# Loading down-projection weights during the up phase, with the output loop split by halves of the columns

**Profiler page.** The page is one execution under the profiler, slowest core; times in us unless marked ns, Lnnn a source line. Parts: engine busy times, 40 slices in busy tenths (PEclk is TensorE's granted clock), DMA queues, the critical chain, the costliest instruction groups (busy, mean ns, idle before and its releaser), DMA issues.

```text
span 1818.1 us, 21928 instructions; the slowest of 8 cores (1800.4 to 1818.1 us)
## 1 busy us (share of the span) xinstructions
PE 1307.0 (72%) x6914; PEld 649.4 (36%) x6914; DVE 677.6 (37%) x1285; ACT 622.4 (34%) x1224; POOL 56.0 (3%) x110
## 2 busy tenths in 40 slices
PE   0245557886187776788785766773899999936998
PEld 0123223333153332333233644331344444412443
DVE  0224562343345553555553254675121221211222
ACT  2567553444324444556552110575111111100000
POOL 1100000000000000000000000000000000000000
PEclk9976678988589996778876555997899999968999
DMA  5764400400001113000001352453522021064332
GB/s 148 194 188 148 128 18 10 70 1 1 2 29 53 55 51 64 1 1 1 1 1 50 93 170 74 130 172 86 77 47 35 13 47 24 1 98 87 116 116 93
DMA packets 68699, 122.36 MB, mean 67 GB/s; under 512 B 13134, under 2 KB 38872, under 8 KB 68582
## 3 DMA queue, kind: packets, MB, share of 16 engines
q0 software_dynamic: 33488, 50.42, 13.8%
q1 hardware_dynamic: 35099, 70.55, 12.2%
HBM read 119.87 MB, written 26.33 MB: 80 GB/s over the span
## 4 chain that ended last, share of the span: by engine, by line
PE 51%; DVE 17%; DMA 12%; ACT 9%; issue 8%; SPq 1%; DVEq 1%; ACTq 0%; POOL 0%; POOLq 0%
PE ps L245 49%; ACT arena L261 8%; DVE arena L271 5%; DVE arena L280 4%; DMA arena<-xp 4%; DVE arena L265 4%; DMA arena<-w_ada 3%; DMA arena<-w_down 3%; PE ps L250 2%; DVE arena L839 2%; DVE arena L274 1%; ACT arena L279 1%; DVE arena L286 1%; DMA arena<-w_up 1%; DMA arena<-w_in 1%
## 5 line engine op out<-in xcount | busy, mean ns | idle before, releaser
L245 PE MATMUL ps<-arena 128*128 128x512 bf16 (+12 forms) x6250 | 1200.1, 348 | 378.2 <-DVE arena L280 81.8
L245 PEld LDWEIGHTS ps<-arena 128*128 128x128 bf16 (+7 forms) x6250 | 563.1, 114 | 1010.6 <-issue 580.4
L261 ACT ACTIVATE arena<-ps 128x512 bf16<-128x512 f32 (+8 forms) x554 | 262.0, 500 | 622.0 <-PE ps L245 582.7
L271 DVE TENSOR_TENSOR arena<-ps,arena 128x512 bf16<-128x512 f32 (+7 forms) x284 | 175.3, 623 | 512.3 <-PE ps L245 441.2
L261 ACT ACTIVATE arena<-arena 128x512 f32<-128x512 f32 (+9 forms) x365 | 203.4, 558 | 204.1 <-DVE arena L271 92.5
L250 PE MATMUL ps<-arena 128*128 128x128 f32 (+2 forms) x664 | 116.3, 326 | 126.6 <-ACT arena L261 90.5
L271 DVE TENSOR_TENSOR arena<-arena 128x512 bf16<-128x512 f32 (+8 forms) x158 | 108.4, 686 | 110.3 <-ACT arena L261 82.7
L250 PEld LDWEIGHTS ps<-arena 128*128 128x128 f32 (+2 forms) x664 | 86.9, 159 | 151.3 <-issue 148.0
L839 DVE RECIPROCAL arena<-ps 64x512 f32<-64x512 f32 x33 | 110.5, 3350 | 51.1 <-PE ps L245 51.1
L265 DVE TENSOR_SCALAR arena<-arena 128x128 bf16<-128x128 bf16 (+6 forms) x341 | 93.4, 275 | 94.5 <-ACT arena L261 50.7
L265 DVE TENSOR_SCALAR arena<-ps,arena 128x128 bf16<-128x128 f32 (+2 forms) x192 | 58.9, 307 | 100.1 <-PE ps L245 46.0
(11 more groups left out here) (20 smaller groups left out, 55.9 us busy)
## 6 DMA issues: line engine op xcount, KB each, us to landing
arena<-w_ada POOLq DMA_DIRECT2D x24, 1024.0 KB, 7.9
arena<-xp SPq DMA_DIRECT2D x32, 512.0 KB, 4.4
arena<-ck SPq DMA_DIRECT2D x32, 256.0 KB, 3.0
arena<-cv SPq DMA_DIRECT2D x32, 256.0 KB, 3.0
x_scratch<-arena SPq DMA_DIRECT2D x16, 512.0 KB, 2.9
arena<-x_scratch SPq DMA_DIRECT2D x16, 512.0 KB, 4.0
yp<-arena SPq DMA_DIRECT2D x16, 512.0 KB, 2.8
arena<-w_in POOLq DMA_DIRECT2D x5, 1024.0 KB, 8.6
```

Source lines behind the costliest of these rows:

```text
L245: return P.op("tensor", lambda e: e.matmul(out=out, lhsT=lhsT, rhs=rhs, start=start, stop=stop, skip_group_check=True), reads=reads, write ...
L261: return P.op("scalar", lambda e: e.activation(out=out, in_=in_, func=func, **kw), reads=reads, writes=writes)
L271: return P.op(eng, lambda e: e.tensor_tensor(out=out, in0=in0, in1=in1, op=op), reads=reads, writes=writes)
```

**Timings so far.**

| what | value |
|---|---|
| time, median of 2 runs | 1821.59 us (1821.4 to 1821.77) |
| profiled execution, its own time | 1819.59 us |
| its span, slowest core | 1818.1 us (cores 1800.4 to 1818.1) |
| TensorE busy (PE) | 1307.0 us, 72% |
| VectorE busy (DVE) | 677.6 us, 37% |
| ScalarE busy (ACT) | 622.4 us, 34% |
| GpSimd busy (POOL) | 56.0 us, 3% |
| chain that ended last | PE 51%, DVE 17%, DMA 12%, ACT 9%, issue 8% |

**Task.**

```python
def _modulation(c, w_ada, b_ada):
    mod = jax.nn.silu(c) @ w_ada + b_ada          # (b, 6 * 1024), six vectors
    return jnp.split(mod[:, None, :], 6, axis=-1)

# in _layer, D_MODEL = 1024, D_FF = 2816:
    h = _rmsnorm(x, norm2_g) * (1 + sc2) + sh2
    x = x + g2 * ((jax.nn.silu(h @ w_gate) * (h @ w_up)) @ w_down)
```

**Modification.** The casts of w_ada move from ScalarE to VectorE. The weight groups of the up phase have 256 instead of 512 columns. `wd0` gets memory of its own beside them, and its three loads are recorded at hidden block 3 of the up phase. The loads of `wd1` still follow the up phase. The output loop has the half outside and the row tile inside, so `yt` and `x1r` hold 512 columns, and load, residual add and store are done for each half tile.

```diff
     def mod_dma(g):
         sl_ = g % 2
         DMA("gpsimd", wa32[sl_], w_ada_v[:, :, g * 256:(g + 1) * 256], [], [wab[sl_]], f"wa{sl_}")
-        CP("scalar", wa16[sl_], wa32[sl_], [wab[sl_]], [wa16b[sl_]])
+        CP("vector", wa16[sl_], wa32[sl_], [wab[sl_]], [wa16b[sl_]])
...
-    wg = [alloc((8, 512), BF16) for _ in range(2)]
-    wu = [alloc((8, 512), BF16) for _ in range(2)]
+    wgu_off = top[0]
+    wg = [alloc((8, 256), BF16) for _ in range(2)]
+    wu = [alloc((8, 256), BF16) for _ in range(2)]
...
+    wd0 = alloc((NF, 512), BF16)
+    wdb = [Buf(), Buf()]
...
     for f in range(NF):
-        g4, fo = f // 4, f % 4
-        s_ = g4 % 2
+        g2, fo = f // 2, f % 2
+        s_ = g2 % 2
         if fo == 0:
-            ncol = min(512, DFF - g4 * 512)
-            DMA("gpsimd", wg[s_][:, :, 0:ncol], w_gate_v[:, :, g4 * 512:g4 * 512 + ncol], [], [wgb[s_]], f"wg{s_}")
-            DMA("gpsimd", wu[s_][:, :, 0:ncol], w_up_v[:, :, g4 * 512:g4 * 512 + ncol], [], [wub2[s_]], f"wu{s_}")
+            DMA("gpsimd", wg[s_], w_gate_v[:, :, g2 * 256:g2 * 256 + 256], [], [wgb[s_]], f"wg{s_}")
+            DMA("gpsimd", wu[s_], w_up_v[:, :, g2 * 256:g2 * 256 + 256], [], [wub2[s_]], f"wu{s_}")
+        if f == 3:
+            for (f0, f1) in ((0, 8), (8, 16), (16, NF)):
+                DMA("gpsimd", wd0[:, f0:f1, :], w_down_v[:, f0:f1, 0:512], [], [wdb[0]], "wd0")
...
     P.epoch()
-    top[0] = slot0 + NF * TT_ * 2
-    wd0 = alloc((NF, 512), BF16)
-    yt = [alloc((D,), F32) for _ in range(2)]
+    top[0] = wgu_off
+    yt = [alloc((512,), F32) for _ in range(2)]
     ytb = [Buf() for _ in range(2)]
+    x1r = [alloc((512,), F32) for _ in range(2)]
+    x1rb = [Buf() for _ in range(2)]
...
+    wdb[1] = Buf()
...
-    for half in range(2):
-        for (f0, f1) in ((0, 8), (8, 16), (16, NF)):
-            DMA("gpsimd", wd[half][:, f0:f1, :], w_down_v[:, f0:f1, half * 512:(half + 1) * 512], [], [wdb[half]],
-                f"wd{half}")
-    gate_tiles(G2, G2b, 1024)
-    for i in range(17):
...
-        DMA("sync", x1r[slot][0:R], x1s[tok0:tok0 + R, :], [x1s_b[i]], [x1rb[slot]], f"x1r{slot}")
...
-        for half in range(2):
+    for (f0, f1) in ((0, 8), (8, 16), (16, NF)):
+        DMA("gpsimd", wd1[:, f0:f1, :], w_down_v[:, f0:f1, 512:1024], [], [wdb[1]], "wd1")
+    gate_tiles(G2, G2b, 1024)
+    cnt5 = 0
     for half in range(2):
+        for i in range(17):
+            R, tok0 = tile_rows(i)
+            slot = cnt5 % 2
...
+            DMA("sync", x1r[slot][0:R], x1s[tok0:tok0 + R, half * 512:(half + 1) * 512], [x1s_b[i]], [x1rb[slot]],
+                f"x1r{slot}")
...
             for f in range(NF):
                 MM(ps[0:R, :], hid[:, f, tok0:tok0 + R], wd[half][:, f, :], f == 0, f == NF - 1,
                    [hidb[f][ci], wdb[half]], [pb])
-            TT("vector", yt[slot][0:R, half * 512:(half + 1) * 512], ps[0:R, :], Gt[0:R, half * 512:(half + 1) * 512],
-               ALU.mult, [pb, G2b], [ytb[slot]])
-        TT("vector", yt[slot][0:R], yt[slot][0:R], x1r[slot][0:R], ALU.add, [x1rb[slot]], [ytb[slot]])
-        dst = O["yp"][tok0:tok0 + R, :] if i < 16 else O["ys"]
-        DMA("sync", dst, yt[slot][0:R], [ytb[slot]], [Buf()], f"yout{slot}")
+            TT("vector", yt[slot][0:R], ps[0:R, :], Gt[0:R, half * 512:(half + 1) * 512], ALU.mult, [pb, G2b],
+               [ytb[slot]])
+            TT("vector", yt[slot][0:R], yt[slot][0:R], x1r[slot][0:R], ALU.add, [x1rb[slot]], [ytb[slot]])
+            dst = O["yp"][tok0:tok0 + R, half * 512:(half + 1) * 512] if i < 16 else O["ys"][:, half * 512:(half + 1) * 512]
+            DMA("sync", dst, yt[slot][0:R], [ytb[slot]], [Buf()], f"yout{slot}")
```

More of the change, by code:

```diff
@@ L1052, in build_program @@
     silb = [Buf() for _ in range(2)]
-    P5S = top[0]
+    wd0 = alloc((NF, 512), BF16)
+    wdb = [Buf(), Buf()]
     print("P5 top", top[0])
@@ L1056, in build_program @@
     w_up_v = I["w_up"].rearrange("(k p) n -> p k n", p=128)
+    w_down_v = I["w_down"].rearrange("(f p) n -> p f n", p=128)
     chunks = [(512 * j, 512, [4 * j + t for t in range(4)]) for j in range(4)] + [(S, 64, [16])]
@@ L1078, in build_program @@
     P.epoch()
-    top[0] = slot0 + NF * TT_ * 2
-    wd0 = alloc((NF, 512), BF16)
-    yt = [alloc((D,), F32) for _ in range(2)]
+    top[0] = wgu_off
+    yt = [alloc((512,), F32) for _ in range(2)]
     ytb = [Buf() for _ in range(2)]
+    x1r = [alloc((512,), F32) for _ in range(2)]
+    x1rb = [Buf() for _ in range(2)]
     print("P5b top", top[0])
-    hT_off = None
     wd1 = hT.rearrange("p a t -> p (a t)")[:, 0:NF * 512].rearrange("p (f n) -> p f n", f=NF)
+    wdb[1] = Buf()
     cflat = catC.rearrange("p a t -> p (a t)")
@@ L1088, in build_program @@
     G2b = Buf()
-    x1r = [cflat[:, 4 * D:6 * D].bitcast(F32), cflat[:, 6 * D:8 * D].bitcast(F32)]
-    x1rb = [Buf() for _ in range(2)]
     wd = [wd0, wd1]
-    wdb = [Buf(), Buf()]
-    w_down_v = I["w_down"].rearrange("(f p) n -> p f n", p=128)
+    for (f0, f1) in ((0, 8), (8, 16), (16, NF)):
+        DMA("gpsimd", wd1[:, f0:f1, :], w_down_v[:, f0:f1, 512:1024], [], [wdb[1]], "wd1")
+    gate_tiles(G2, G2b, 1024)
+    cnt5 = 0
     for half in range(2):
-        for (f0, f1) in ((0, 8), (8, 16), (16, NF)):
-            DMA("gpsimd", wd[half][:, f0:f1, :], w_down_v[:, f0:f1, half * 512:(half + 1) * 512], [], [wdb[half]],
-                f"wd{half}")
-    gate_tiles(G2, G2b, 1024)
-    for i in range(17):
-        R, tok0 = tile_rows(i)
-        slot = i % 2
-        ci = i // 4 if i < 16 else 4
-        DMA("sync", x1r[slot][0:R], x1s[tok0:tok0 + R, :], [x1s_b[i]], [x1rb[slot]], f"x1r{slot}")
-        Gt = G2[0] if i < 16 else G2[1]
-        for half in range(2):
+        for i in range(17):
+            R, tok0 = tile_rows(i)
+            slot = cnt5 % 2
+            cnt5 += 1
+            ci = i // 4 if i < 16 else 4
+            DMA("sync", x1r[slot][0:R], x1s[tok0:tok0 + R, half * 512:(half + 1) * 512], [x1s_b[i]], [x1rb[slot]],
+                f"x1r{slot}")
+            Gt = G2[0] if i < 16 else G2[1]
             ps, pb = PS()
```

**Effect.** Change in run time: -3.4%.

The changed kernel takes 1758.01 us in the median of 11 runs, the kernel before 1821.72 us in the median of 10. The ratio is 0.9659, 95% interval 0.963 to 0.9688: about 62 us less. The profiled execution after has a span of 1756.5 us on its slowest core (core 3), against 1818.1 us before (core 4). Some executions were disturbed and slower in either kernel; the ratios here compare undisturbed ones.

A forecast was written before the change was run, and what follows sets the result against it. At three stations the engine setting the time stands still or queues: TensorE waiting for weights at two, gapless ScalarE in the first phase. Savings 47 + 6 + 13 - 6 = 60 us give 1762 us, range 1738 to 1787.

The forecast's parts named there:

- The turn: Up phase to down projection: both TensorE waits for w_down, 43.2 us, go; with 4 us for slow products, 47 us saved.
- The slow products behind a wait: After a w_down wait, 22 TensorE products take 6.71 us instead of 4.75; 4 us saved, counted within the 47.
- The start of the up phase: TensorE waits 23.7 us for w_gate and 3.2 for w_up; first pieces with half the columns save 6 us.
- The casts: First phase: 24 w_ada casts leave gapless ScalarE for VectorE; some 14, 26 us, lie in the busy part; half counted, 13 us.
- The repeated load, add and store of x1: Output loop: one SyncE order makes each half tile take 4.6 to 5.3 us against TensorE's 4.75; costs 6 us.
- The way to slower: Up phase: 44 narrower loads plus w_down need some 377 us of queue against 317; time near 1832 us; slower: 0.03.

**Why the prediction came true, and where its sum was off.**

The prediction said 1762 us, 60 us less; measured are 1758 us, 62 us less by the ratio. The main cause of the gain is the turn between the two stages of the feed-forward block. TensorE waited 43.2 us there for the down-projection weights, and now not at all: from the first product of the up phase to the last of the down projection it is busy in one piece of 486.0 us. With the early load and the loop split both undone, the casts and the narrower groups kept, the kernel took 1799.0 us, with two waits of 27.8 and 18.3 us; that is 41 us of the 62, or 44.8 us in the mean of the cores.

- **The turn, predicted 47 us, measured 44.8.** The two waits went for the reason given; of the slow products behind them, 4 of the 47 us, only a part did (next point). Two steps were needed: with only the loop split (early load undone) the kernel took 1783.3 us and one wait of 25.7 us for the first half of the weights came back; with only the early load (loop order undone) it took 1777.0 us and one wait of 19.0 us for the second half came back. The loads behind the turn are not faster now (three take over 30 us, two of them with waits of 10.6 and 10.4 us between issues); they lie under some 80 us of products that don't need them.
- **The slow products behind a wait, predicted 4 us, measured about 2.6.** In the kernel before, the 22 products after the first wait took 6.71 us where 4.75 is usual. The granted clock was 1.00 in 1590 to 1600 us, ahead of the wait, 0.51 in 1602 to 1629 us, while TensorE stood still, and 0.70 in 1629 to 1636.5 us: it fell from its 2.4 GHz level to the 1.2 GHz one and rose again under work. The Trainium skill, "TensorE: Matmul & The Clock Gate", section "What's actually happening", says that the throttled state is the default and activity releases it; the trace agrees, with the 0.51 in the wait and the 1.00 in 1600 to 1750 us of the changed kernel. But the prediction tied the slow products to the wait alone. In the changed kernel the clock also fell to 0.50 at the turn, in 1585 to 1590 us of the slowest core, and the profile shows no wait there: TensorE was ending eight small gate products, five rows deep, that now stand between the two stages. With early load and loop split both undone, the two groups of 22 products behind the waits took 3.8 us longer than usual in the mean of the cores; in the changed kernel the first group still takes 1.2 us longer.
- **The start of the up phase, predicted 6 us, measured 6.0.** With early load and split both undone, the part of the kernel from the first w_gate load on was still 6.0 us shorter than before, in the mean of the cores. Between the first issue of w_gate and the first product lie 8.3 us now, 11.6 before, on the slowest core, and the 3.2 us for w_up are gone. Most of the remaining 20.2 us wait is no load: w_gate is issued 11.9 us after TensorE's last work, once the phase before has ended on all engines.
- **The casts, predicted 13 us, measured 13 to 14.** With the casts alone put back on ScalarE the kernel took 1772.1 us. Each is now 1.223 us on VectorE instead of 1.895 on ScalarE; 1.2 had been estimated from the cast of 512 columns. The Trainium skill, "VectorE: DVE Perf Modes", section "The perf-mode tier table", gives 1227 ns for a copy of 2048 fp32 elements in SBUF; the trace agrees, 1223 ns. Half of the 26 us of casts was a guess, and it held: ScalarE's share of the chain in the first phase fell from 21.3% to 9.9%, but that of VectorE's scaling steps rose from 20.7% to 32.1%. That the total came out at 13 is partly luck: only 9.5 us of it appear in the first phase, which the prediction spoke of.
- **The repeated load, add and store of x1, predicted 6 us against the gain, measured nothing.** This is the term that was mis-sized. With the loads of x1 on a queue of their own the time was 1756.9 us, the same. The prediction had put one turn of that order at 4.6 to 5.3 us, with loads of 3.0 to 4.0 us, against the 4.75 us of TensorE's products. The loads land in 3.2 us in the median and a turn took 4.5 us in the mean on the slowest core, so the wait for x1, 5.9 us at 1615 us, had shrunk to none by 1723 us. On another core, at 4.7 us a turn, the last add came 5.7 us after the last product, but that core was not the slowest. This is not so in every kernel: with the early load alone undone the core that ended last trailed by 10.2 us.
- **The way to slower, 44 narrower loads one after the other at 8 us each, did not happen.** Its count was wrong: 2816 columns in groups of 256 are 11 loads of w_gate and 11 of w_up, 22 in all. At 8 us each, with the three of w_down, that would be some 200 us, well within the 317 us of the up phase. Those of w_gate land in 5.7 us in the median, and GpSimd waits some 27 us for TensorE before each later pair.

Without the 6 us taken off, the terms of the prediction add to 66 us; the measured ones, 44.8, 6.0 and 13.4 us, add to 64, where the kernel gained 62 us. That the forecast came within 2 us of this is partly luck: the 6 us taken off for x1 were not there, some 2 us of the turn were not either, and the measured terms, which are means over the cores, add to 2 us more than the slowest core shows. Open is why the casts on VectorE also shorten the stretch behind the first phase: of the 13.4 us, 9.5 are there at the convolution state's store and 3.9 come later, about 2.4 of them in the attention stage, whose code is unchanged.

**What to carry to other kernels.**

A wait for weights at the turn of two stages goes only if every weight that is needed early has been loaded, or stands behind enough work that doesn't need it. Here loading half of it ahead and ordering the loop so that the other half is needed late removed one wait each. Before shifting work from a full engine to a freer one, count only part of its time, since the freer engine has a chain of its own. And where a finer loop makes a short round of load, add and store, compare its length with the time of the products above it: only as far as it is shorter are delays made up, here within 108 us on one core and not by the end on another. Look, too, at what else stands at such a turn: small work that a wait had covered, here 4.5 us of gate products, comes onto the path when the wait goes. No run here moves it.

**What the runs showed of the hardware that was not expected.**

A weight load of half the columns (512 KB written) landed in 5.7 us in the median, one of the full width (1024 KB) in 8.3 us (w_gate in both kernels): half of the data for 0.7 of the time.

The granted clock of TensorE fell where the profile shows no wait: it was 0.50 in 1585 to 1590 us of the changed kernel, where eight products of five rows stand between long runs of products of 128 rows.

And the cores differ more than the stages would suggest, in pairs. In the profiled execution before, cores 0, 2, 4 and 6 ended at 1816.3 to 1818.1 us and cores 1, 3, 5 and 7 at 1800.4 to 1802.1. After the change the spread is 1736.9 to 1756.5 us, and again one core of each pair (0 and 1, 2 and 3, and so on) ended 8.9 to 12.3 us behind the other. Which of the two it is changes from pair to pair and from run to run; why is not shown. The slowest core sets the time, so the mean over the cores told the terms apart better than any one core.
